# Experts stage: context rows transposed as full zero-padded tiles, and a per-block wait in the first down product

### What does this kernel compute?

```python
def _expert_choice_ffn(u, w_router_l, w_gate_l, w_up_l, w_down_l):
    B, N, D = u.shape                                   # D = 1024, EXPERT_FF = 1024
    cap = EC_CAPACITY_FACTOR * N // N_EXPERTS           # 256 latent, 16 context
    aff = jax.nn.softmax(jnp.einsum('bnd,de->ben', u, w_router_l), axis=1)
    gate, idx = lax.top_k(aff, cap)
    xs = jax.vmap(lambda ub, ib: ub[ib])(u, idx)
    hid = silu(einsum('becd,edf->becf', xs, w_gate_l)) * einsum('becd,edf->becf', xs, w_up_l)
    out = einsum('becf,efd->becd', hid, w_down_l) * gate[..., None]
    return zeros((N, D)).at[idx.reshape(-1)].add(out.reshape(-1, D))
```

### What does the change do?

XC becomes 128 rows high. GpSimd sets it to zero once, at the start of the stage, and the gathers then fill its first 16 rows. The transpose of the context tokens takes all 128 rows against the whole identity and writes 128 columns of T in place of 16; the columns behind the first 16 are not read. The wait for all eight blocks of gated units ahead of the down product goes, and in d = 0 the products of block f wait for block f.

```diff
-        XG, XC = m.sb("ex_XG", [P, 2, D]), m.sb("ex_XC", [CAP_CTX, D])
+        XG, XC = m.sb("ex_XG", [P, 2, D]), m.sb("ex_XC", [P, D])
...
+                nc.gpsimd.memset(XC[:, :], 0.0).then_inc(s_zero, 1)
...
                     pool.wait_ge(s_si, e + 1)
+                    if first:
+                        pool.wait_ge(s_zero, 1)
                     for i in range(3):
                         n = P if i < 2 else CAP_CTX
-                        dst = XG[:, i, :] if i < 2 else XC[:, :]
+                        dst = XG[:, i, :] if i < 2 else XC[0:CAP_CTX, :]
...
                         for i, (c, n) in enumerate(GROUPS):
                             src = XG[:, i, k * P:(k + 1) * P] if i < 2 else XC[:, k * P:(k + 1) * P]
-                            last = nc.tensor.transpose(T[b][:, c:c + n], src, g.ident[0:n, 0:n])
+                            last = nc.tensor.transpose(T[b][:, c:c + P], src, g.ident[:, :])
...
-                    pe.wait_ge(s_h, FB * e + FB)
                     for d in range(DB):
...
                         for f in range(FB):
+                            if d == 0:
+                                pe.wait_ge(s_h, FB * e + f + 1)
                             mm = product(Y[d % 2][:, 0:CAP], high[:, f, c], low[:, f, c], hsH[:, f, :], hsL[:, f, :],
                                          f == 0, f == FB - 1)
```

More of the change, by code:

```diff
@@ L2447, in experts @@
         s_re = [sem("re0"), sem("re1")]
-        s_si, s_so, s_g, s_sc = sem("si"), sem("so"), sem("g"), sem("sc")
+        s_si, s_so, s_g, s_sc, s_zero = sem("si"), sem("so"), sem("g"), sem("sc"), sem("zero")
         def over_experts(eng, body):
```

### Where does the old version spend its time?

How to read it: one execution, slowest core, us unless ns; L and a number is a source line. 1 busy time by engine, 2 the same in 40 slices (tenths; PEclk the granted TensorE clock), 3 DMA queues, 4 the chain that set the end, 5 groups by cost and what they waited for, 6 DMA issues and landing times. The chain is left out here.

```text
span 3234.5 us, 53278 instructions
## 1 busy us (share of the span) xinstructions
PE 2813.3 (87%) x20047; PEld 2495.5 (77%) x20047; DVE 1841.6 (57%) x3831; ACT 1206.3 (37%) x2126; POOL 759.5 (23%) x1203
## 2 busy tenths in 40 slices
PE   6999999878999687869983399999999999999970
PEld 2888788656777576758872399999999999999970
DVE  6666433235555688834546656666666666666635
ACT  3522133213555444323330244444444444444422
POOL 4243000016554446710010001111111111111111
PEclk8999999988999898979985599999999999999995
DMA  7377622438886313143322445555555555555528
GB/s 294 91 244 223 202 89 96 161 89 196 190 197 135 114 42 102 50 139 116 107 112 85 158 157 184 184 183 183 183 183 183 183 183 183 183 183 183 183 54 344
DMA packets 325567, 514.01 MB, mean 159 GB/s; under 512 B 57818, under 2 KB 215650, under 8 KB 323842
## 3 DMA queue, kind: packets, MB, share of 16 engines
q1 hardware_dynamic: 293042, 410.18, 40.1%
q0 software_dynamic: 20256, 67.65, 7.8%
q10 hardware_dynamic: 12096, 33.94, 2.8%
HBM read 404.96 MB, written 122.52 MB: 163 GB/s over the span
## 5 line engine op out<-in xcount | busy, mean ns | idle before, releaser
L2698 DVE TENSOR_TENSOR ex_wlow<-ex_w,ex_whigh 128x2048 fp32r<-128x2048 f32 x192 | 440.1, 2292 | 159.3 <-ACT ex_whigh L2638 159.1
L2638 ACT ACTIVATE ex_whigh<-ex_w 128x2048 fp32r<-128x2048 f32 x192 | 367.0, 1912 | 253.2 <-DMA ex_w<-in_w_up 141.5
L2518 POOL DMA_INDIRECT ff_rows<-ex_YR,ex_sel_out x32 | 82.3, 2572 | 1079.6 <-DVE ex_YC L2690 1074.8
L2526 PE MATMUL ex_Y<-ex_hs_high,ex_whigh 128*128 128x272 f32 x1024 | 302.3, 295 | 17.1 <-DVE ex_hs_low L2714 17.1
L2526 PE MATMUL ex_G<-ex_xs_high,ex_whigh 128*128 128x272 f32 x1024 | 301.1, 294 | 2.3 <-DVE ex_xs_low L2682 2.3
L2528 PE MATMUL ex_G<-ex_xs_high,ex_wlow 128*128 128x272 f32 x1024 | 297.4, 290 | 0.0
L2526 PE MATMUL ex_U<-ex_xs_high,ex_whigh 128*128 128x272 f32 x1024 | 296.9, 290 | 0.0
L2528 PE MATMUL ex_U<-ex_xs_high,ex_wlow 128*128 128x272 f32 x1024 | 296.6, 290 | 0.0
L2528 PE MATMUL ex_Y<-ex_hs_high,ex_wlow 128*128 128x272 f32 x1024 | 296.5, 290 | 0.0
L2527 PE MATMUL ex_G<-ex_xs_low,ex_whigh 128*128 128x272 f32 x1024 | 295.3, 288 | 0.0
L2527 PE MATMUL ex_U<-ex_xs_low,ex_whigh 128*128 128x272 f32 x1024 | 294.9, 288 | 0.0
(11 more groups left out here) (386 smaller groups left out, 7335.8 us busy)
## 6 DMA issues: line engine op xcount, KB each, us to landing
ex_w<-in_w_gate SPq DMA_DIRECT2D x64, 1024.0 KB, 5.3
ex_w<-in_w_up SPq DMA_DIRECT2D x64, 1024.0 KB, 7.7
ex_w<-in_w_down SPq DMA_DIRECT2D x64, 1024.0 KB, 7.0
hg_rows<-hg_pool_rows SPq DMA_DIRECT2D x68, 256.0 KB, 2.9
hp_w<-in_ada_w SPq DMA_DIRECT2D x64, 256.0 KB, 3.7
at_k_high<-key_parts SPq DMA_DIRECT2D x64, 256.0 KB, 4.2
hg_pool_rows<-hp_res ACTq DMA_DIRECT2D x34, 384.0 KB, 2.5
hp_w<-in_w_in SPq DMA_DIRECT2D x48, 256.0 KB, 3.1
```

Of the source, the lines that this page charges most:

```text
L2518: pool.indirect_dma_start(ff_d, bass.IndirectOffsetOnAxis(ap=sel_out[0:n, i:i + 1], axis=0), src, None, compute_op=ALU.add).then_inc(s_sc, 16)
L2526: nc.tensor.matmul(out, wh, xh, start=start, stop=False)
L2638: nc.scalar.activation(h, v, ACT.Copy).then_inc(s_high, 1)
L2698: nc.vector.tensor_tensor(l, v, h, ALU.subtract).then_inc(s_low, 1)
```

### How fast was the old version?

| what | before |
|---|---|
| median of three runs | 3240.25 us |
| the profiled execution: its own time, its span | 3236.21 us, 3234.5 us |
| TensorE busy in the span | 2813.3 us (87%) |
| VectorE, ScalarE busy | 1841.6 us (57%), 1206.3 us (37%) |
| window 2200 to 2280 us (experts): TensorE busy of 80 us | 78.95 us, granted clock 1.00 |
| the same window: VectorE, ScalarE busy, DMA share | 48.62 us, 34.84 us, 0.58 |
| first input transposes of the stage, wait for the gathered XC | 14.4 us, once |
| ScalarE, one copy of 128 x 2048 f32 (L2638) | 1912 ns |

### Did it help?

Faster: a run takes 1.5% less time than it did.

The kernel with the change takes 3190.9 us (median of four runs, 3186.92 to 3196.14); in the same comparison the kernel before takes 3239.32 us. The ratio is 0.9847, with a 95% interval of 0.983 to 0.9864: 48 us less, or 1.5%. The prediction was 3207 us, with a range from 3197 to 3222 us.

What follows compares the result with a forecast made beforehand. The prediction took TensorE to bound the experts stage, busy 78.95 of 80 us. It summed 3240 - 17 (transposes) - 17 (down product) + 1 (zeroing) = 3207 us, between 3197 and 3222 us.

Steps and rivals of the forecast that it cites:

- Transposes: Experts stage, input block pairs: full tiles every 0.12 us, 0.28 us less per pair, 17 us over 60 pairs.
- counter-case: Experts stage: full transposes every 0.17 us and VectorE's evictions make TensorE wait as long; nothing gained, 3241 us.
- Down product: Experts stage, ahead of the down product: waiting for the last gated block, about 1.07 us per expert, goes entirely, 17 us.
- It also lets the saving of the first pair count: Experts stage, first pair of input blocks: removing the down product's wait lets this pair's transpose saving count; no separate size.
- Zeroing: Ahead of the first gather: TensorE waits for XC to be zeroed, a loss of about 1 us.

### Why the direction was right and the gain too small

The main cause of the gain is that TensorE, which sets the pace of the experts, loses 2.86 us of delay in each of them, 1.78 us at the transposes and 1.09 us at a wait: 80.75 us per expert became 77.89 us, and the stretch from the first gate product to the last expert's first down product went from 1262.89 to 1219.49 us, 43.4 us less. In the second profiles it is 1264.21 to 1219.37 us, 44.8 us less. Both mechanisms that were forecast are there, and one of them was sized too small. Of the 16 us between the forecast of 3207 us and the measured 3190.9 us, about 10 us are the transposes, 1 us each the wait and the zeroing, and the rest, some 4 us, lies outside the experts.

**Transposes: right mechanism, too small a size.** The next expert's input blocks are transposed in pairs: six transposes, of which two are of 16 rows before and of 128 rows after, between two products. The forecast was 0.28 us for each pair, from 1.14 to 0.86 us (from the last product ahead to the first one behind), and 17 us over 60 pairs. Measured are 0.70 us per pair, so 0.43 to 0.44 us less; counted to the second product behind it, which now also comes a little sooner, 0.45 us, and 27 us in all. An expert with the wait per block alone took 79.67 us, with both 77.89 us: 1.78 us for four pairs, the same 0.45 us each. The step that failed is "I expect equal full tiles to follow one another every 0.12 us, so that the pair needs 0.14 + 6 x 0.12 = 0.86 us". The five steps between transposes are about 0.11 us each. The sixth, from the last transpose to the first product, was counted as a full step and is 0.03 us, and the first, from the product ahead, is 0.13 us. The kernel before already showed these steps: eight full transposes of the down product's outputs and the step to the product behind them took 0.79 us there, 0.11 us each and 0.03 us at the end. The forecast's strongest counter-case, a step of 0.17 us as in the second block of the old pair, read as the full tile's own pace what was still the effect of the 16-row tile in front of it.

That the cost was the change of the number of rows, and not the work of the small tile, is shown by two kernels and a control. With context tiles of 64 rows in place of 128 the weight loads had 22.7 us of idle time ahead of them again, exactly as with 16 rows, and a pair took 1.08 us from its first transpose to the product behind it (1.00 us with 16 rows, 0.57 us with 128). With the 16-row tiles of a pair moved side by side, so that the number of rows changes twice in a pair and not four times, it took 0.75 us in place of 1.00 us. And in the kernel before, transposes with 16 weight columns but all 128 rows took the same 0.11 us each as full ones. The Trainium skill states, in TensorEngine Tiling (Array Packing), Key Properties: "Changing tiling mode (not just tile) drains the TensorE". The trace would fit it, with 0.18 us of idle time ahead of each of the 128 context loads when they have fewer rows and none when they have 128; but the page does not say that a transpose of fewer rows is such a change, and no run here shows that it is.

**Down product: right, and close in size.** TensorE used to wait ahead of the down product until all eight blocks of gated units were split; now the products of each block wait for that block. The forecast was that the wait of about 1.07 us per expert goes entirely, for 17 us. It did: the page has 0.0 us there in place of 17.1 us. With the wait per block alone, an expert took 79.67 us in place of 80.75 us, 1.09 us less. With the last expert's 1.93 us (from its last up block to its down product it took 4.96 us, now 3.03 us) the sum is about 18 us. The counter-case, that VectorE would make TensorE wait as long at the next transposes, did not come: all 25.2 us of waiting ahead of input transposes fall in the first expert.

**"It also lets the saving of the first pair count": right.** The first pair of an expert stands right ahead of that wait. With the full tiles and the old wait, this pair still took 2.12 us up to the down product, and the waits grew from 17.1 to 20.9 us; an expert took 79.42 us. The two halves alone save 1.33 and 1.09 us per expert, both together 2.86 us. The difference, 0.44 us, is this pair.

**Zeroing: it lasts as forecast, but costs nothing.** The forecast was that TensorE waits about 1 us longer for the first gather. GpSimd's memset of XC lasted 0.95 us, and the first wait for the gather grew from 14.43 to 15.29 us. But this is not the wait that ends last there. ScalarE evicts the first transposed block only behind three copies of weights, the third of which waits for its DMA; it starts the eviction 22.51 us behind the last matmul ahead of the stage before, and 22.47 us with the change:

```profile
1836.42 0.80 ACT L2614 ACTIVATE ex_xs<-ex_T,mod_shift,mod_scale 128x256 f32<-128x256 f32 x2
```

```profile
1830.87 0.80 ACT L2618 ACTIVATE ex_xs<-ex_T,mod_shift,mod_scale 128x256 f32<-128x256 f32 x2
```

So the first gate product comes 34.31 us behind that matmul before and 34.27 us with the change, and the term is nothing.

**What the sum could not hold.** In the profiles of the kernel before and of the change that go with the measured result, the spans differ by 49.3 us, and the experts explain 43.4 us of it; 5.5 us come from an earlier start of the experts (last matmul ahead of them at 1808.40 us in place of 1813.91 us). That is not the change: in a second profile of the change it was at 1815.30 us. Taken off the median before of 3239.32 us, the 43.4 to 44.8 us give about 3195 us, just below the lower bound of 3197 us; the measured 3190.9 us has some 4 us more. These lie within what the stages ahead vary between executions. The traces drift apart in several places up to about 1460 us and hardly from there to the experts (17.55 and 17.67 us between the earliest and the latest); why, stays open.

### What carries over to other kernels?

When a short tile stands among full ones on a TensorE that sets the pace, read the idle time ahead of its weight load and the distances of starts on both sides of it: here, padding to the full number of rows removed the cost, putting the short tiles side by side removed more than half of it, and padding to half the rows removed none. A saving that ends in front of a wait is worth nothing until the wait is moved, so price two such changes together. Size a new sequence step by step, the last one into the next operation too, from a stretch of the old trace that already runs such a sequence, and compare kernels by the stretch that changed when the stages ahead vary by more than the gain's uncertainty.

### What did the runs show of the hardware?

- A transpose of 64 of 128 rows is dearer in a stream of full tiles than one of 16 rows (a pair of blocks took 1.08 and 1.00 us from its first transpose to the next product), and both are dearer than one of 128 rows (0.57 us).
- Two 16-row transposes in a row start 0.08 us apart, and full ones 0.11 us.
- Transposes with 128 rows and only 16 weight columns run at the pace of full ones: eight and the step to the next product took 0.79 us, as eight full ones did.
- A down product's first matmul starts 0.03 us behind a full transpose, but 0.16 us behind a 16-row one; the second follows 0.21 and 0.23 us later.
- The same code ahead of the experts ended anywhere from 1808 to 1826 us in eight executions, while an expert of the loop repeated to 0.02 us.
